# Prompt attention scores: two matmuls over stacked high and low keys in place of three

## The chip, the cores and the metric

The kernel runs on one core of a Trainium2 chip. The metric is the device time of one execution in microseconds; three timed runs of the kernel before gave a median of 902.18 us. The engines are named as in the profile: PE is TensorE (matmuls and turns), ACT is ScalarE, DVE is VectorE, POOL is GpSimd, SP issues most of the loads.

## What is computed

One layer of a streaming encoder for a prompt of 512 rows and a sample of 64 rows with 1024 cached keys. The change touches the attention with forgetting: 8 heads of 64 features, causal.

```python
def one_block(args):
    qblk, cblk, pblk = args
    s = jnp.einsum('bqhd,bkhd->bhqk', qblk, k).astype(jnp.float32) * scale
    s = s + (cblk[:, :, :, None] - ck_t[:, :, None, :])
    causal = pblk[:, None] >= k_pos[None, :]
    s = jnp.where(causal[None, None], s, -jnp.inf)
    p = jax.nn.softmax(s, axis=-1)
    return jnp.einsum('bhqk,bkhd->bqhd', p.astype(v.dtype), v)
```

Around it stand the input projection `h @ w_in` (pool inputs u, q, k, v, forget logits), a pooling mixer, the output projection, cross-attention into 256 memory tokens, and a convolutional feed-forward layer.

## The kernel before

**Precision.** A matmul operand of type fp32r holds the high part of an fp32 value; the kernel keeps a low part beside it (value less high part) and forms each product as high x high + high x low + low x high, three matmuls.

**Layout of queries and keys.** A pair of heads shares the 128 partitions (rows): the even head's 64 features lie in rows 0 to 63, the odd head's in rows 64 to 127. `k_hi` and `k_lo` hold the pair's keys so, 512 prompt and 64 sample columns. `q_hi` and `q_lo` hold the queries of the two heads in column ranges of their own, with zeros in the other head's rows (line 775 clears both tiles once). So a matmul over all 128 rows with one head's queries as weights gives that head's scores alone.

**Steps.** The attention stage is one loop of steps over all engines, 4 pairs (j) of 11 entries (e): entries 0 to 3 are the even head's four blocks of 128 queries (128, 256, 384 and 512 keys), 4 to 7 the odd head's, 8 and 9 the sample of both heads over two blocks of 512 cached keys, and 10 the sample over its own 64 keys. At step s, PE forms the scores of entry s (lines 1978 to 1992; the bank is one of two, so it waits until DVE has taken the scores of two steps before), turns the probabilities of entry s - 3 (line 2011; at steps 2 and 5 of a pair also half of the cached keys, line 2000), does one to four units of the input projection for the next pair (line 2028; eight units make half of the 576 columns of q or of k), and multiplies the values for entry s - 4 (lines 2047 and 2056). DVE adds the decay and takes the minimum (lines 1567 and 1578), ACT forms the exponential (1085; for the sample 1089, once all three sample entries have been taken), and ACT and DVE evict the turned probabilities as high and low parts (`pt`, through the helpers at 944 and 441), the cached keys (`kc_hi`, `kc_lo`) and the outputs (`o_aux`, 1611 to 1620).

**The eviction of the next pair's queries and keys.** When a half of the projection is complete, `finish_half` stands first in the following step: on ACT the high parts (`q_hi`, or `k_hi` and the full keys `k_new` for the output), on DVE, which waits for the last of these, the low parts. The halves come at steps 2 (first half of q), 5 (second of q), 8 (first of k) and 10 (second of k). In pairs 0 to 2 they belong to the next pair; in pair 3 the projection makes pool inputs instead, which DVE alone copies. The first pair's queries and keys are evicted whole before the loop, in `finish_q` and `finish_k`.

**Order.** Each engine runs its queue in order. ACT also rounds the weights (line 432), copies `b_hi` and `vc_both` at step 6, and DVE or POOL form the low parts of weights. Step e = 0 of the next pair waits for the low parts of its keys (`acc_free`).

Of the kernel before, what the change touches and what calls it, by code (L numbers as in the profile page):

```python
# [22 lines left out]
F32R = mybir.dt.float32r  # L23
X = mybir.AxisListType.X
P = 128
# [16 lines left out]
def build(nc, a, o):  # L42
# [3 lines left out]
    T = TP + TS  # L46
# [70 lines left out]
    with ctx:  # L117
# [59 lines left out]
        q_hi = place("q_hi", [P, 2, 2 * T], F32R)  # L177
        q_lo = place("q_lo", [P, 2, 2 * T], F32R)
        Q_AT = (0, T + TS)
        k_hi = place("k_hi", [P, 2, T], F32R)  # L180
        k_lo = place("k_lo", [P, 2, T], F32R)
        k_new = place("k_new", [P, PAIRS, T])
        RUN, ROW = [0, 2, 4, 7], 7
        decay_p = place("decay_p", [P, 2, ROW + NT, P])
# [207 lines left out]
        def by_half(x):  # L392
            return x.rearrange("p (h t) -> p h t", h=2)
# [121 lines left out]
        def half_task(i):  # L515

            n, half = W_QK + 2 + i // 2, i % 2
            return n, half, (n - W_QK) // 2, (n - W_QK) % 2

        def query_pieces(q, acc, half):  # L520

# [414 lines left out]
        def _(act):  # L936
# [6 lines left out]
            def copy(out, x, scale=1.0):  # L943
                return nc.scalar.activation(out, x, ACT.Copy, scale=scale)  # L944
# [86 lines left out]
            copy(hi_slots(own_both[:]), by_head(vs_sum[:]), scale)  # L1031
            copy(v_out[0:TS, NT, :], vs_sum[:], scale).then_inc(v_copied, 1)

            def finish_q(j):

                n, b, acc = W_QK + 2 * j, j % 2, ACC[0]
                act.wait_ge(weight_used, n + 1)
                if j >= 2:
                    act.wait_ge(scores_done, ENTRIES * (j - 1))
                copy(by_half(q_hi[0:DH, b, 0:T]), halves(acc[0:DH]), QSCALE)  # L1040
                for d, x in second_head(q_hi[DH:P, b], acc[DH:P]):
                    ins = copy(d, x, QSCALE)
                ins.then_inc(qk_hi_ready, 1)

            def finish_k(j):
                n, b, acc = W_QK + 2 * j + 1, j % 2, ACC[j == 0]
                act.wait_ge(weight_used, n + 1)
                copy(by_half(k_hi[:, b, :]), halves(acc))
                copy(by_half(k_new[:, j, :]), halves(acc)).then_inc(qk_hi_ready, 1)

            def finish_half(i):

                n, half, j, keys = half_task(i)
                if n >= W_U:
                    return
                b, acc = j % 2, ACC[0]
                if half == 0:
                    act.wait_ge(half_done, i // 2 + 1)
                else:
                    act.wait_ge(weight_used, n + 1)  # L1060
                if keys:
                    c = slice(half * H, half * H + H)
                    copy(k_hi[:, b, c], acc[:, half, 0:H])
                    ins = copy(k_new[:, j, c], acc[:, half, 0:H])
                else:
                    if j >= 2:
                        act.wait_ge(scores_done, ENTRIES * (j - 1))
                    for d, x in query_pieces(q_hi[:, b], acc, half):
                        ins = copy(d, x, QSCALE)
                ins.then_inc(half_hi_ready, 1)  # L1070
# [274 lines left out]
        def _(dve):  # L1345
# [93 lines left out]
            def value_low(t):  # L1439
# [28 lines left out]
            scaled_minus(lo_slots(own_both[:]), by_head(vs_sum[:]), stat[0:TS, 48 + NT:49 + NT],  # L1468
                         f32(hi_slots(own_both[:]))).then_inc(v_free, 1)

            def finish_q(j):
                b, acc = j % 2, ACC[0]
                dve.wait_ge(qk_hi_ready, 2 * j + 1)
                scaled_minus(by_half(q_lo[0:DH, b, 0:T]), halves(acc[0:DH]), QSCALE, by_half(f32(q_hi[0:DH, b, 0:T])))
                for (d, x), (hi, _) in zip(second_head(q_lo[DH:P, b], acc[DH:P]), second_head(q_hi[DH:P, b], acc[DH:P])):
                    ins = scaled_minus(d, x, QSCALE, f32(hi))
                ins.then_inc(acc_free, 1)

            def finish_k(j):
                b, acc = j % 2, ACC[j == 0]  # L1480
                dve.wait_ge(qk_hi_ready, 2 * j + 2)
                minus(by_half(k_lo[:, b, :]), halves(acc), by_half(f32(k_hi[:, b, :]))).then_inc(acc_free, 1)

            def finish_half(i):

# [11 lines left out]
                else:  # L1497
                    dve.wait_ge(half_hi_ready, i + 1)
                    if keys:
                        c = slice(half * H, half * H + H)  # L1500
                        ins = minus(k_lo[:, b, c], acc[:, half, 0:H], f32(k_hi[:, b, c]))
                    else:
                        for (d, x), (hi, _) in zip(query_pieces(q_lo[:, b], acc, half), query_pieces(q_hi[:, b], acc, half)):
                            ins = scaled_minus(d, x, QSCALE, f32(hi))
# [363 lines left out]
        def _(pe):  # L1868
# [98 lines left out]
            for s in range(STEPS):  # L1967
                j, e = divmod(s, ENTRIES)
                if s < N_ENTRIES:
# [9 lines left out]
                    if e < 2 * NT:  # L1979
                        c = Q_AT[e // NT] + e % NT * P  # L1980
                        c = slice(c, c + P)
                        for q, kk in ((q_hi, k_hi), (q_hi, k_lo), (q_lo, k_hi)):
                            ins = mm(bank[:, 0:w], q[:, b, c], kk[:, b, 0:w], start=(q is q_hi and kk is k_hi), stop=(q is q_lo))  # L1983
                    elif e < ENTRIES - 1:
                        c = slice((e - 2 * NT) * 512, (e - 2 * NT) * 512 + 512)
                        pe.wait_ge(turn_ready, TURN[("K", j, 1)] + 1)
                        for q, kk in ((q_hi, kc_hi), (q_hi, kc_lo), (q_lo, kc_hi)):
                            ins = mm(bank, q[:, b, TP:TP + P], kk[:, c], start=(q is q_hi and kk is kc_hi), stop=(q is q_lo))
                    else:
                        for q, kk in ((q_hi, k_hi), (q_hi, k_lo), (q_lo, k_hi)):  # L1990
                            ins = mm(bank[:, 0:TS], q[:, b, TP:TP + P], kk[:, b, TP:T], start=(q is q_hi and kk is k_hi), stop=(q is q_lo))
                    ins.then_inc(scores_done, 1)
                for t in turns_of(s):
                    what = TURNS[t]
# [397 lines left out]
```

## Time and profile before

| | us |
|---|---|
| three timed runs, median (lowest to highest) | 902.18 (901.16 to 902.34) |
| profiled execution, time | 902.74 |
| its span | 901.0 |
| PE busy | 863.4 (96%) |
| DVE busy | 520.1 (58%) |
| ACT busy | 369.2 (41%) |
| attention loop, four pairs of about 30 us | 68 to about 198 |

The busy share of PE is a mean over stages. A profile's chain of waits names, at each moment, the engine that ended last; a row of the timeline carries in brackets how long its engine was idle before it and for whom it waited. Matmuls overlap, so their cost in a row of them is the distance between two starts, not the duration shown. All times below are from the start of the span.

### The profile page before, as it was taken

The numbers are of one execution on the slowest core, as the hardware profiler recorded it, in microseconds if no ns is written. First come the engines' busy times: TensorE is split into PE (matmuls) and PEld (weight loads), VectorE is DVE, ScalarE is ACT, GpSimd is POOL, SyncE is SP. The second block draws the span as 40 slices with busy tenths as digits, with TensorE's granted clock in tenths as the row PEclk, the third lists the DMA queues.
The fourth block names the chain that finished last, engine by engine and source line by source line (L and its number), as shares of the span: only waits on it lengthen the run. The fifth ranks groups of instructions, "written<-read, shape, count | busy, mean of one in ns | idle before, by whom it ended". The sixth has DMA issues, their size and how long they took to land.

```text
span 901.0 us, 16114 instructions
## 1 busy us (share of the span) xinstructions
PE 863.4 (96%) x6155; PEld 831.8 (92%) x6155; DVE 520.1 (58%) x944; ACT 369.2 (41%) x597; POOL 105.3 (12%) x176
## 2 busy tenths in 40 slices
PE   6989999989999999999999999999999999999996
PEld 4888988978997899989999999999999999999996
DVE  2885767667665566565667555423565642455634
ACT  6575666536435553352443333211333321233314
POOL 5014566443000020000000000000000000000000
PEclk9999999979999999999999999999999999999998
DMA  6256434217327543110332322323223323232222
GB/s 206 87 174 171 119 103 110 61 36 251 98 86 273 178 117 117 48 48 25 92 95 71 93 85 78 88 75 91 72 70 93 93 70 93 71 93 70 60 81 107
DMA packets 116507, 91.22 MB, mean 101 GB/s; under 512 B 3136, under 2 KB 107798, under 8 KB 116211
## 3 DMA queue, kind: packets, MB, share of 16 engines
q1 hardware_dynamic: 111331, 73.51, 27.1%
q0 software_dynamic: 5136, 17.17, 6.4%
q8 instruction: 26, 0.43, 0.2%
q14 instruction: 14, 0.11, 0.0%
HBM read 81.32 MB, written 9.35 MB: 101 GB/s over the span
## 4 chain that ended last, share of the span: by engine, by line
PE 82%; DVE 8%; ACT 4%; DMA 3%; issue 3%; SPq 0%; POOL 0%; DVEq 0%; ACTq 0%
PE ps L411 61%; PE ps L2028 3%; PE ps L1901 3%; PE ps L2172 3%; PE ps L2228 2%; PE ps L2178 1%; PE ps L2257 1%; PE ps L2278 1%; PE ps L2011 1%; PE ps L1983 1%; DMA x_tok<-in_x_sample 1%; DMA kc_raw<-in_cache_fox_k 1%; DMA w_raw<-in_w_mk 1%; DVE y_tok L1862 1%; DVE w_lo L437 1%
## 5 line engine op out<-in xcount | busy, mean ns | idle before, releaser
L437 DVE TENSOR_TENSOR w_lo<-w_raw,w_hi 128x1024 fp32r<-128x1024 f32 x103 | 126.8, 1231 | 172.8 <-ACT w_hi L432 171.0
L411 PE MATMUL ps<-a_hi,w_hi 128*128 128x288 f32 x896 | 193.5, 298 | 3.0 <-DVE w_lo L437 0.9
L411 PE MATMUL ps<-a_hi,w_lo 128*128 128x288 f32 x896 | 192.4, 296 | 0.0
L411 PE MATMUL ps<-a_lo,w_hi 128*128 128x288 f32 x896 | 192.3, 296 | 0.0
L432 ACT ACTIVATE w_hi<-w_raw 128x1024 fp32r<-128x1024 f32 x109 | 115.1, 1056 | 187.9 <-PE ps L411 179.1
L411 PEld LDWEIGHTS ps<-a_hi,w_hi 128*128 128x128 f32 x896 | 144.8, 189 | 4.3 <-issue 2.2
L411 PEld LDWEIGHTS ps<-a_hi,w_lo 128*128 128x128 f32 x896 | 144.8, 189 | 0.0
L411 PEld LDWEIGHTS ps<-a_lo,w_hi 128*128 128x128 f32 x896 | 144.7, 189 | 0.0
L411 PE MATMUL ps<-b_hi,w_hi 128*128 128x288 f32 x576 | 123.9, 297 | 1.0 <-DVE b_lo L444 1.0
L411 PE MATMUL ps<-b_hi,w_lo 128*128 128x288 f32 x576 | 123.4, 296 | 0.0
L411 PE MATMUL ps<-b_lo,w_hi 128*128 128x288 f32 x576 | 123.3, 296 | 0.0
L411 PEld LDWEIGHTS ps<-b_hi,w_hi 128*128 128x128 f32 x576 | 92.7, 189 | 1.5 <-DVE b_lo L444 1.3
L411 PEld LDWEIGHTS ps<-b_hi,w_lo 128*128 128x128 f32 x576 | 92.8, 189 | 0.0
L411 PEld LDWEIGHTS ps<-b_lo,w_hi 128*128 128x128 f32 x576 | 92.8, 189 | 0.0
L931 POOL DMA_DIRECT2D out_conv_state_prompt<-conv_tok x1 | 0.6, 567 | 423.3 <-ACT conv_tok L944 423.3
L2028 PE MATMUL ps<-a_hi,w_hi 128*128 128x288 f32 x128 | 41.7, 326 | 0.0
L1317 ACT ACTIVATE conv_a<-gate,par 128x578 f32<-128x578 f32 x22 | 19.2, 873 | 50.7 <-DVE par L1821 50.7
L2028 PE MATMUL ps<-a_lo,w_hi 128*128 128x288 f32 x128 | 38.3, 299 | 0.0
L2028 PE MATMUL ps<-a_hi,w_lo 128*128 128x288 f32 x128 | 38.2, 298 | 0.0
L441 DVE TENSOR_TENSOR pt<-ps,pt 128x512 fp32r<-128x512 f32 (+4 forms) x44 | 22.0, 499 | 16.8 <-ACT pt L944 16.6
L944 ACT ACTIVATE pt<-ps 128x512 fp32r<-128x512 f32 (+4 forms) x44 | 19.8, 450 | 28.1 <-PE ps L2011 19.1
L1322 ACT ACTIVATE silu<-conv_a 128x578 f32<-128x578 f32 x22 | 15.2, 689 | 38.4 <-DVE conv_a L1831 38.4
(374 smaller groups left out, 1386.1 us busy)
## 6 DMA issues: line engine op xcount, KB each, us to landing
w_raw<-in_w_up SPq DMA_DIRECT2D x44, 512.0 KB, 3.8
w_raw<-in_w_down SPq DMA_DIRECT2D x16, 512.0 KB, 3.8
w_raw<-in_w_in SPq DMA_DIRECT2D x15, 512.0 KB, 4.1
w_raw<-in_w_o SPq DMA_DIRECT2D x8, 512.0 KB, 3.9
w_raw<-in_w_mq SPq DMA_DIRECT2D x8, 512.0 KB, 3.8
w_raw<-in_w_mo SPq DMA_DIRECT2D x8, 512.0 KB, 3.8
w_raw<-in_w_mk SPq DMA_DIRECT2D x6, 512.0 KB, 4.1
w_raw<-in_w_down SPq DMA_DIRECT2D x8, 384.0 KB, 3.4
```

Of the source, the lines that this page charges most:

```text
L411: mm = nc.tensor.matmul(acc[:, h, 0:H], w[slot][:, c], x[:, k, h * H:h * H + H], start=(k == first and w is w_hi and x is x_hi), stop=(k = ...
L432: nc.scalar.activation(w_hi[slot][:], w_raw[slot][:], ACT.Copy).then_inc(weight_hi_ready, 1)
L437: nc.vector.tensor_tensor(w_lo[slot][:], w_raw[slot][:], w_hi[slot][:].bitcast(F32), ALU.subtract).then_inc(weight_lo_ready, 1)
L441: return nc.vector.tensor_tensor(out, x, hi, ALU.subtract)
L944: return nc.scalar.activation(out, x, ACT.Copy, scale=scale)
L1317: nc.scalar.activation(conv_a[:, 2:TE], gate[:, 2:TE], ACT.Identity, bias=par[:, 3:4], scale=par[:, 2:3]).then_inc(conv_first, 1)
L1322: nc.scalar.activation(silu[:, 0:TE - 2], conv_a[:, 2:TE], ACT.Silu).then_inc(silu_ready, 1)
L1862: nc.vector.scalar_tensor_tensor(y_tok[0:r, t, :].rearrange("p (b c) -> p b c", b=2), final_bank(t)[0:r], stat[0:r, 56 + t:57 + t], g_fina ...
L1901: ins = mm(b, flat_a[x][:, k * T + t * P:k * T + t * P + P], w[n % 2][:, c], start=(k == 0 and x == 0 and w is w_hi), stop=(k == KT - 1 an ...
L2028: ins = mm(ACC[0][:, half, 0:H], w[n % 2][:, k * P:k * P + P], x[:, k, half * H:half * H + H], start=(k == 0 and w is w_hi and x is a_hi), ...
L2172: ins = mm(banks[t][:, h], x[:, k, t * P:t * P + P], w_hi[slot][:, h * 512:h * 512 + 512], start=(k == 0 and x is mem_hi), stop=False)
L2228: ins = mm(out, flat_b[x][:, col:col + P], kk[:, int(s == SAMPLE), k, :], start=(f == 0 and x == 0 and kk is mk_hi), stop=(f == 1 and x == 1))
```

## The change

Keys of the prompt are laid out per head: `k_both[:, b, h, :]` holds head h's high keys in that head's own 64 rows and its low keys in the other 64 rows. The high queries of a head now stand in both halves of the rows, so that one matmul of `q_hi` with `k_both` gives high x high + high x low; `q_lo`, whose other half is still zero, gives low x high with the same keys. The sample's own 64 keys keep the old layout in `k_own` and its three matmuls; the cached keys are as before. On ACT a second copy of each query piece and split key pieces are added, on DVE split key pieces. The tiles take the same room as before.

```diff
-        k_hi = place("k_hi", [P, 2, T], F32R)
-        k_lo = place("k_lo", [P, 2, T], F32R)
+        k_both = place("k_both", [P, 2, 2, TP], F32R)
+        k_own = place("k_own", [P, 2, 2, TS], F32R)
...
+        def key_pieces(acc, half):
+
+            w = H if half == 0 else TP - H
+            return slice(half * H, half * H + w), [(h, slice(h * DH, h * DH + DH), slice(DH - h * DH, P - h * DH), acc[h * DH:h * DH + DH, half, 0:w])
+                                                   for h in range(2)]
...
+            def second_copy(b, acc, half):
+
+                c, heads = key_pieces(acc, half)
+                for h, _, other, x in heads:
+                    copy(q_hi[other, b, Q_AT[h] + c.start:Q_AT[h] + c.stop], x, QSCALE)
+
+            def keys_high(b, acc, half):
+
+                c, heads = key_pieces(acc, half)
+                for h, own, _, x in heads:
+                    ins = copy(k_both[own, b, h, c], x)
+                return copy(k_own[:, b, 0, :], acc[:, 1, TP - H:H]) if half else ins
...
                 copy(by_half(q_hi[0:DH, b, 0:T]), halves(acc[0:DH]), QSCALE)
+                for half in range(2):
+                    second_copy(b, acc, half)
...
-                copy(by_half(k_hi[:, b, :]), halves(acc))
+                keys_high(b, acc, 0)
+                keys_high(b, acc, 1)
                 copy(by_half(k_new[:, j, :]), halves(acc)).then_inc(qk_hi_ready, 1)
...
-                    copy(k_hi[:, b, c], acc[:, half, 0:H])
+                    keys_high(b, acc, half)
                     ins = copy(k_new[:, j, c], acc[:, half, 0:H])
                 else:
                     if j >= 2:
                         act.wait_ge(scores_done, ENTRIES * (j - 1))
+                    second_copy(b, acc, half)
                     for d, x in query_pieces(q_hi[:, b], acc, half):
                         ins = copy(d, x, QSCALE)
...
+            def keys_low(b, acc, half):
+
+                c, heads = key_pieces(acc, half)
+                for h, own, other, x in heads:
+                    ins = minus(k_both[other, b, h, c], x, f32(k_both[own, b, h, c]))
+                return minus(k_own[:, b, 1, :], acc[:, 1, TP - H:H], f32(k_own[:, b, 0, :])) if half else ins
...
-                        c = slice(half * H, half * H + H)
-                        ins = minus(k_lo[:, b, c], acc[:, half, 0:H], f32(k_hi[:, b, c]))
+                        ins = keys_low(b, acc, half)
...
-                        for q, kk in ((q_hi, k_hi), (q_hi, k_lo), (q_lo, k_hi)):
-                            ins = mm(bank[:, 0:w], q[:, b, c], kk[:, b, 0:w], start=(q is q_hi and kk is k_hi), stop=(q is q_lo))
+                        for q in (q_hi, q_lo):
+                            ins = mm(bank[:, 0:w], q[:, b, c], k_both[:, b, e // NT, 0:w], start=(q is q_hi), stop=(q is q_lo))
```

The order of instructions at three places. ACT from the end of step 7 to the first copy of step 8 (the end of one pair's prompt entries, with the first half of the next pair's keys), before:

```order
L1085 ACTIVATE prob_p,fox_stat<-prob_p,fox_stat 128x512 [waits scores_taken]
L432 ACTIVATE w_hi_51<-w_raw_49 128x1024 [waits weight_used,weight_landed0]
L944 ACTIVATE k_hi<-ps 128x288 [waits half_done]
L944 ACTIVATE k_new<-ps 128x288
L944 ACTIVATE pt<-ps 128x2x128 [waits pv_done,turn_done]
```

and now:

```order
L1108 ACTIVATE prob_p,fox_stat<-prob_p,fox_stat 128x512 [waits scores_taken]
L432 ACTIVATE w_hi_51<-w_raw_49 128x1024 [waits weight_used,weight_landed0]
L950 ACTIVATE k_both<-ps 64x288 [waits half_done]
L950 ACTIVATE k_both<-ps 64x288
L950 ACTIVATE k_new<-ps 128x288
L950 ACTIVATE pt<-ps 128x2x128 [waits pv_done,turn_done]
```

One copy of 128 rows has become two of 64 ahead of `k_new`, whose end releases DVE.

DVE at steps 9 and 10 of a pair (the score of the second block of cached keys, the second half of the next pair's keys, the sample's own score and its minimum), before:

```order
L1578 ISA prob_s,fox_stat<-ps,decay_s 128x512 [waits scores_done]
L1578 ISA fox_stat 128x1
L1590 RECIPROCAL fox_stat<-fox_stat 128x2 [waits exp_done]
L441 TENSOR_TENSOR pt<-ps,pt 128x3x128 [waits turn_hi_ready]
L441 TENSOR_TENSOR k_lo<-ps,k_hi 128x288 [waits half_hi_ready]
L1578 ISA prob_s,fox_stat<-ps,decay_s 128x64 [waits scores_done]
L1578 ISA fox_stat 128x1
L1583 TENSOR_REDUCE fox_stat<-fox_stat 128x1 [waits scores_taken]
```

and now:

```order
L1608 ISA prob_s,fox_stat<-ps,decay_s 128x512 [waits scores_done]
L1608 ISA fox_stat 128x1
L1620 RECIPROCAL fox_stat<-fox_stat 128x2 [waits exp_done]
L441 TENSOR_TENSOR pt<-ps,pt 128x3x128 [waits turn_hi_ready]
L441 TENSOR_TENSOR k_both<-ps,k_both 64x224 [waits half_hi_ready]
L441 TENSOR_TENSOR k_both<-ps,k_both 64x224
L441 TENSOR_TENSOR k_own<-ps,k_own 128x64
L1608 ISA prob_s,fox_stat<-ps,decay_s 128x64 [waits scores_done]
L1608 ISA fox_stat 128x1
L1613 TENSOR_REDUCE fox_stat<-fox_stat 128x1 [waits scores_taken]
```

Three subtractions stand in place of one ahead of the sample's last score.

ACT at step 2 of a pair (the first half of the next pair's queries, between the rounding of a weight tile and the cached keys) now:

```order
L432 ACTIVATE w_hi_52<-w_raw_50 128x1024 [waits weight_used,weight_landed1]
L950 ACTIVATE q_hi<-ps 64x288 [waits scores_done,half_done]
L950 ACTIVATE q_hi<-ps 64x288 x3
L950 ACTIVATE kc_hi<-ps 128x512 [waits scores_done,turn_done]
L950 ACTIVATE pt<-ps 64x128 [waits pv_done,turn_done]
```

Before, two copies of 64x288 stood there instead of four.

## Rows read from the trace of the kernel before

**Rows 1.** The page, part 1: busy us, share of the span, instructions.

```profile
PE 863.4 (96%) x6155; PEld 831.8 (92%) x6155; DVE 520.1 (58%) x944; ACT 369.2 (41%) x597; POOL 105.3 (12%) x176
```

**Rows 2.** Busy time by stage, one pair: us, engines' busy us, clock, DMA.

```profile
106.40:136.50 30.10, 28.67 (x215) 26.93 (x214) 20.45 (x65) 20.13 (x49) 18.13 (x30) 1.00 0.42 107
```

**Rows 3.** Chain of waits from 106 to 129: start, us, what the time went to.

```profile
113.28 0.23 PE ps L2069 x2
...
113.59 0.13 ACT pt L944
...
121.63 0.31 ACT k_new L944
...
121.97 0.06 DVE k_lo L441
...
126.40 0.17 DVE fox_stat L1583
```

**Rows 4.** Timeline of PE, the longest wait: start, us, instruction, idle before it.

```profile
128.03 0.63 PE L2011 MATMUL ps<-ident,prob_s 128*128 128x128 f32 x4 [1.14 <-ACT prob_s L1089]
```

**Rows 5.** Timeline of PE: second and third score matmul of 512, 128, 256 columns.

```profile
106.53 0.39 PE L1983 MATMUL ps<-k_lo,q_hi 128*128 128x512 f32 x1
106.76 0.40 PE L1983 MATMUL ps<-k_hi,q_lo 128*128 128x512 f32 x1
...
108.37 0.27 PE L1983 MATMUL ps<-k_lo,q_hi 128*128 128x128 f32 x1
108.48 0.28 PE L1983 MATMUL ps<-k_hi,q_lo 128*128 128x128 f32 x1
...
110.67 0.28 PE L1983 MATMUL ps<-k_lo,q_hi 128*128 128x256 f32 x1
110.79 0.28 PE L1983 MATMUL ps<-k_hi,q_lo 128*128 128x256 f32 x1
```

**Rows 6.** Timelines of ACT, DVE and PE at steps 2 and 3.

```profile
134.22 0.82 ACT L944 ACTIVATE q_hi<-ps 64x288 fp32r<-64x288 f32 x2
...
135.08 0.92 DVE L444 SCALAR_TENSOR_TENSOR q_lo<-ps,q_hi 64x288 fp32r<-64x288 f32 x2 [0.48 <-ACT q_hi L944]
...
136.51 0.69 DVE L441 TENSOR_TENSOR kc_lo<-ps,kc_hi 128x512 fp32r<-128x512 f32 x1
...
137.26 0.33 PE L2011 MATMUL ps<-ident,prob_p 128*128 128x128 f32 x1
```

**Rows 7.** Timelines of ACT and DVE, second key half; then a group by form.

```profile
123.16 0.41 ACT L944 ACTIVATE k_hi<-ps 128x288 fp32r<-128x288 f32 x1
123.47 0.41 ACT L944 ACTIVATE k_new<-ps 128x288 f32<-128x288 f32 x1
...
125.33 0.53 DVE L441 TENSOR_TENSOR pt<-ps,pt 128x384 fp32r<-128x384 f32 x1
125.78 0.44 DVE L441 TENSOR_TENSOR k_lo<-ps,k_hi 128x288 fp32r<-128x288 f32 x1
126.15 0.21 DVE L1578 CUSTOM_DVE_ANT_0 prob_s<-ps,decay_s 128x64 f32<-128x64 f32 x1
...
L444 DVE SCALAR_TENSOR_TENSOR q_lo<-ps,q_hi 64x224 fp32r<-64x224 f32 x1 | 0.4, 395 | 0.0
```

**Rows 8.** Timelines of ACT and DVE at step 5.

```profile
113.59 0.49 ACT L944 ACTIVATE pt<-ps 128x384 fp32r<-128x384 f32 x1 [1.44 <-PE ps L2069]
...
114.12 0.56 DVE L441 TENSOR_TENSOR pt<-ps,pt 128x384 fp32r<-128x384 f32 x1 [0.74 <-ACT pt L944]
```

**Rows 9.** Timeline of PE at the first pair's start.

```profile
67.98 0.30 PE L1983 MATMUL ps<-k_hi,q_hi 128*128 128x128 f32 x1 [2.90 <-DVE k_lo L441]
...
75.52 0.66 PE L2000 MATMUL ps<-ident,kc_raw 128*128 128x128 f32 x4 [1.38 <-DMA kc_raw<-in_cache_fox_k]
```

**Rows 10.** Busy time by stage (columns as in rows 2), stretches of low clock.

```profile
69.00:72.50 3.50, 3.50 (x18) 3.50 (x17) 1.45 (x7) 0.54 (x3) 2.20 (x5) 0.52 0.91 212
...
185.20:195.40 10.20, 8.96 (x39) 8.32 (x39) 5.83 (x19) 2.84 (x5) 6.04 (x5) 0.50 0.17 47
```

More of the change, by code:

```diff
@@ L1481, in finish_k @@
                 dve.wait_ge(qk_hi_ready, 2 * j + 2)
-                minus(by_half(k_lo[:, b, :]), halves(acc), by_half(f32(k_hi[:, b, :]))).then_inc(acc_free, 1)
+                keys_low(b, acc, 0)
+                keys_low(b, acc, 1).then_inc(acc_free, 1)
             def finish_half(i):
@@ L1989, in _ @@
                     else:
-                        for q, kk in ((q_hi, k_hi), (q_hi, k_lo), (q_lo, k_hi)):
-                            ins = mm(bank[:, 0:TS], q[:, b, TP:TP + P], kk[:, b, TP:T], start=(q is q_hi and kk is k_hi), stop=(q is q_lo))
+                        for q, low in ((q_hi, 0), (q_hi, 1), (q_lo, 0)):
+                            ins = mm(bank[:, 0:TS], q[:, b, TP:TP + P], k_own[:, b, low, :], start=(q is q_hi and low == 0), stop=(q is q_lo))
                     ins.then_inc(scores_done, 1)
```

## The prediction

> **What bounds the kernel now.** I read the page's busy shares first, then the busy times of the attention stage by pair of heads, then the chain of waits inside one pair, then the single instructions of ACT and DVE that stand in that chain. TensorE (PE) is busy 96% of the span [rows 1], which invites the sum "fewer matmuls, less time". The change touches only the attention stage, 76 to 195 us, four pairs of about 30 us. In the pair at 106.4 PE is busy 28.67 of 30.10 us, DVE 20.45, ACT 20.13 [rows 2]. But the chain of waits says that a pair has two halves with different limits [rows 3]. From the turn of the sample's probabilities at 128.03 round to the end of step 5 (113.51 in the pair shown) the chain lies on PE. Then ACT takes over at 113.59, hands to DVE and back, and PE is reached again only at 128.03: 14.4 of 30.1 us belong to ACT and DVE. There PE stands still for 1.14 us, waiting for the exponential of the sample [rows 4]. In this half a matmul less is worth nothing, and every instruction more on ACT or DVE moves the end.
>
> **What it removes.** One of three matmuls in each of the eight prompt entries of a pair, 32 in all. Start to start, with the next matmul waiting for nothing, the one removed takes 0.23 us at 512 columns, 0.12 at 256 and 0.11 at 128 [rows 5]; for 384 I take 0.17, halfway between 256 and 512. That is 2 x 0.63 = 1.26 us per pair, 5.0 us for four. Only the entries in the PE half count: steps 1 to 5 (256, 384, 512, 128 and 256 columns), 0.75 us per pair. Steps 6 and 7 lie under the ACT and DVE chain, and step 0 stands just before the wait at 128.03.
>
> **What it adds.** ACT and DVE evict by halves of 288 columns, in step order. The pieces of 64 rows cost about what 128 rows cost, since a row's time goes with its columns: k_hi of 128 rows and 288 columns takes 0.41 us [rows 7], q_hi of 64 rows and 288 columns 0.41 [rows 6]. So a split piece is a piece added. And the pieces do not overlap: two q_hi pieces, rows 0 to 63 and 64 to 127, take 0.82 us end to end, two q_lo pieces 0.92 [rows 6], while k_new starts 0.31 us after k_hi and the sample's score 0.37 us after k_lo [rows 7], each before its predecessor has ended. I take 0.42 us for a further ACT piece of 288 columns and 0.46 for a DVE one.
>
> *First query half, step 2.* Two second copies go ahead of the two old pieces on ACT: 2 x 0.42 = 0.84. Behind them on ACT waits kc_hi, and DVE waits for the last piece with q_lo, then the score of step 2, then kc_lo. In the pair at 136 ACT goes into q_hi without an idle moment before it, DVE from q_lo through to kc_lo, which ends at 137.20, and PE's next turn starts at 137.26 [rows 6]: this side chain already meets PE exactly. So PE is late by 0.84 less the one entry saved ahead of the chain (step 1, 0.12): +0.72. The savings of steps 2 and 3 vanish in that wait. Steps 4 and 5 then give back 0.11 + 0.12: +0.49 at the end of step 5.
>
> *Second query half, step 5.* Two more copies on ACT, under 0.42 each. ACT stands idle 1.44 us before the next pt copy, waiting for PE [rows 8]; that covers ACT. DVE comes to q_lo 0.8 us later and has 0.74 us idle before its own pt step of that moment [rows 8], and PE by then runs 0.49 us late itself. Cost 0; uncovered it would be up to 0.84.
>
> *First key half, step 8.* On ACT two pieces of 64x288 stand in place of one of 128x288 ahead of k_new: 0.84 against 0.31, +0.53. k_new ends at 121.94 and DVE starts k_lo at 121.97 [rows 3], so this goes straight into the chain. DVE then has two pieces, 0.92 against 0.37: +0.55.
>
> *Second key half, step 10.* ACT's two extra pieces are covered: ACT leaves this half at 123.88, DVE comes to k_lo at 125.78 [rows 7]. DVE's own three pieces are not: the chain lies on DVE from 121.97 to the minimum at 126.40 [rows 3], for which ACT's exponential waits, and k_lo stands ahead of the sample's last score. Two of 64x224 at 0.40 and one of 128x64 at about 0.14 more, with no overlap ahead (0.07), make 1.03 against 0.37 [rows 7]: +0.67.
>
> So a pair that carries the next pair's keys through this chain adds 0.53 + 0.55 + 0.67 = 1.75 us to PE's longest wait.
>
> **The sum.** Pairs 1 and 2: 0.49 + 1.75 = 2.24 each. Pair 0 also evicts the next pair's queries and keys, but starts otherwise. Before it, the first keys go from one piece to five on DVE; PE's first score waits 2.90 us for k_lo and, a few us on, 1.38 us for the cache's keys [rows 9]. The delay, 1.2 us on ACT and some 1.6 on DVE, hides in part under the second wait, in part it comes out again as a later score of steps 2 and 5. Bounds: -0.46 + 1.75 = 1.29 (all hidden, steps 3 to 5 saved) and 2.24 (as in the other pairs). I take 1.8, about the middle, since no row tells more. Pair 3 evicts no queries or keys: only the 0.75 us are saved there. Together 1.8 + 4.48 - 0.75 = 5.5. The profiled execution took 902.74 us (span 901.0, the rest lies around it): 908.3 us. The median before, 902.18, is 0.6 lower; the forecast compares with both as about +0.6%.
>
> The overlap is the term least shown: no row before has a DVE subtraction that reads rows 0 to 63 and writes rows 64 to 127, as the key pieces do. If the new pieces overlapped as k_hi and k_new do, the terms would be 0.62 for the queries and 0.31, 0.37 and 0.45 for the keys, 1.40 per pair, 0.67 for pair 0, and 2.7 us in all: 905.4. I stay near the rows of 64 rows each, which show the same alternation of rows.
>
> The Trainium skill ("VectorE: DVE Perf Modes", section "Two Vector instructions with no wait between them") says that an instruction whose input or output starts in another quarter of the partitions than the last one's starts only when all earlier ones have finished. By that rule the keys' pieces never overlap, and the sum stays 5.5; without it, it would be the 2.7 above. The q_lo rows agree with it (0.92 for two of 0.45 to 0.46).
>
> The Trainium skill ("ScalarE: Activation LUTs", section "Rules for kernel authors") budgets about 0.3 us per ACTIVATE and 0.83 ns per element, which for a 288-column piece is an estimate of 0.54 us. By it the two query pieces of pairs 1 and 2 and the key piece of pairs 0 to 2 would cost 0.12 us more each, seven in all, and the sum would be 6.3. The rows show 0.41, and I keep them.
>
> **Rivals.**
> (a) *The copies hide.* ACT and DVE idle about 10 us of each pair [rows 2], and if the order of waits shifts so that the pieces fall into these gaps, PE alone counts and all 32 matmuls come off: 902.74 - 5.0 = 897.7; if only the PE half gains, 4 x 0.75 = 3.0 off, 899.7. It decides if PE's wait of 1.14 us does not grow. Against it: the pieces stand in the very instructions that the chain runs through. Chance 0.08.
> (b) *A draw.* The pieces overlap as in the lower bound, and the first pair hides all, and PE's turn at step 3 has more slack than the 0.06 us shown: then 3 x 1.13 for the keys less 4 x 0.75 is +0.4, 903.1. Chance 0.09.
> (c) *The clock falls in the new waits.* PE's granted clock drops to half (1.2 GHz) twice in this stage, once about 1 us after the wait of 2.90 us, for some 3.5 us (0.52 there), and once for 10.2 us [rows 9, 10]. PE's idle time in a pair would be 32.34 - (28.67 - 1.26) = 4.9 us instead of 1.4, some 1.2 of it at step 3 and the rest near the end. A fall of the shorter kind costs (1 - 0.52) x 3.5 = 1.7 us where PE sets the pace: 910.0 for one, 913.4 for one in each of three pairs. For it: the stretch ahead of a fall was one of waiting. Against it: the waits of 1.14 us caused none, and the new ones stand apart. It could also go the other way, if the fall at 185.2 is missed because its wait comes at another moment. Chance 0.26 for one or more falls.
>
> **How the numbers follow.** My forecast, without a new fall, has 0.57; (c) 0.26; (b) 0.09; (a) 0.08. A measurement of this kernel can tell about 0.2% (1.8 us) from no change. Slower by more than that: 0.57 + 0.26 = 0.83, with a little of the forecast's lower end lost and of (b) won. The range runs from 904.6, below the overlapped bound, to 911.6, two falls; it leaves out (a), (b) and three falls.
>
> **What would show it.** Right: two score matmuls per prompt entry; PE's wait before the sample's turn grown from 1.14 us, with DVE's key pieces and ACT's exponential ahead of it; a new wait of PE for kc_lo at step 3; about 32.3 us per pair for the pairs at 106.4 and 136.5, and less than before in the last. DVE's 64x288 key pieces at 0.44 to 0.47 us, start to start the same. Wrong: a pair of 30 us or less; key pieces that start 0.3 us apart; PE running through step 3 without a wait; or an added delay in a later stage, which the change does not touch.

## The result: slower by 1.4%, and the profile after

The changed kernel took 914.17 us in the median of four runs (913.25 to 914.73), the kernel before 901.67 us beside it; the ratio is 1.0140, with a 95% interval from 1.0128 to 1.0152. That is 12.5 us more, where the forecast was 5.5 more (908.3 us, range 904.6 to 911.6). The sign was right, the size was not. The profiled execution took 914.66 us, its span is 912.7 us.

The first part of the page, which answers to [rows 1]:

```profile
PE 862.8 (95%) x6123; PEld 829.7 (91%) x6123; DVE 524.3 (57%) x957; ACT 378.9 (42%) x626; POOL 105.2 (12%) x176
```

PE has the 32 matmuls less, ACT has 29 and DVE 13 instructions more. PE is busy as long as before (863.4 us) although it does less: matmuls at half clock take longer, and the next view shows them. It gives busy times by stage (columns as in [rows 2]; after PE's, PEld's, DVE's, ACT's and POOL's busy times come the granted clock, DMA share and GB/s). I cut the attention stage at the turns of the sample's probabilities, and ahead of the first of them where PE ends its last projection (first score less its wait: 67.98 - 2.90 = 65.08 in [rows 9], 65.09 before rounding). The kernel before:

```profile
65.09:97.93 32.84, 27.44 (x192) 26.21 (x192) 20.91 (x63) 19.71 (x46) 16.84 (x27) 0.95 0.62 158
97.93:128.03 30.10, 28.67 (x214) 26.93 (x214) 20.46 (x64) 20.14 (x50) 18.14 (x29) 1.00 0.42 108
128.03:158.19 30.16, 28.67 (x214) 26.94 (x214) 20.45 (x64) 20.10 (x50) 18.14 (x29) 1.00 0.40 106
158.19:189.93 31.74, 28.48 (x201) 26.65 (x202) 21.85 (x64) 17.02 (x41) 18.69 (x24) 0.93 0.24 65
```

The changed kernel, and below it the four stretches of half clock (1.2 of 2.4 GHz) in this stage and just behind it:

```profile
65.79:102.17 36.38, 28.38 (x183) 26.23 (x183) 23.18 (x70) 23.37 (x57) 17.02 (x28) 0.91 0.59 147
102.17:134.57 32.40, 27.79 (x206) 25.68 (x206) 21.60 (x67) 22.60 (x57) 17.97 (x29) 1.00 0.38 99
134.57:168.52 33.95, 29.29 (x205) 27.18 (x206) 21.62 (x67) 22.59 (x57) 18.08 (x29) 0.95 0.35 95
168.52:200.80 32.28, 27.52 (x195) 25.93 (x195) 21.58 (x64) 16.94 (x41) 18.70 (x24) 0.92 0.22 59
69.50:76.32 6.82, 6.02 (x25) 6.05 (x26) 3.50 (x11) 1.99 (x5) 4.31 (x8) 0.50 0.94 250
134.35:137.76 3.41, 3.19 (x14) 3.22 (x15) 2.15 (x6) 1.55 (x5) 3.04 (x6) 0.50 0.02 5
168.48:171.90 3.42, 3.38 (x15) 3.41 (x16) 2.15 (x6) 1.39 (x4) 3.04 (x6) 0.50 0.06 11
199.20:206.03 6.83, 5.27 (x24) 5.21 (x24) 2.73 (x7) 2.27 (x4) 3.50 (x3) 0.50 0.00 0
```

| stretch | before | after | difference | forecast |
|---|---|---|---|---|
| up to the end of PE's last projection | 65.09 | 65.79 | +0.70 | 0 |
| pair 0 | 32.84 | 36.38 | +3.54 | +1.8 |
| pair 1 | 30.10 | 32.40 | +2.30 | +2.24 |
| pair 2 | 30.16 | 33.95 | +3.79 | +2.24 |
| pair 3 | 31.74 | 32.28 | +0.54 | -0.75 |
| behind (span less last turn) | 711.1 | 711.9 | +0.8 | 0 |

Pair 1, the only one that runs at full clock (1.00), is the forecast to 0.06 us. The excess lies where the clock is low: the start, where the low stretch of 3.4 us [rows 10] has become 6.8, and pairs 2 and 3, where two new ones of 3.4 us stand. The one at the end of pair 3 was there before, and is now shorter (6.8 for 10.2 us). The 0.70 us ahead of pair 0 are no effect of the change that I can show: in the profiled executions of all kernels below, this first stretch took 64.99 to 66.11 us with the new keys and 64.40 to 66.02 with the old.

The timeline of PE in the changed kernel, its main waits up to the first of the two new falls (start, us, instruction, idle before it and what ended it):

```profile
70.30 0.45 PE L2013 MATMUL ps<-k_both,q_hi 128*128 128x128 f32 x1 [4.50 <-DVE k_own L441]
...
112.12 0.33 PE L2041 MATMUL ps<-ident,prob_p 128*128 128x128 f32 x1 [1.23 <-DVE kc_lo L441]
...
129.27 0.50 PE L2077 MATMUL ps<-pt,v_both 128*128 128x256 f32 x2 [1.24 <-DVE pt L441]
...
132.91 0.30 PE L2013 MATMUL ps<-k_both,q_hi 128*128 128x128 f32 x1 [0.53 <-DVE fox_stat L1608]
...
134.57 0.66 PE L2041 MATMUL ps<-ident,prob_s 128*128 128x128 f32 x2 [1.24 <-ACT prob_s L1112]
```

The first waits 4.50 us where it waited 2.90 [rows 9]. The second is the forecast's new wait for kc_lo at step 3. The last is the wait of 1.14 us of [rows 4], but it grew by 0.10 us only, as it does without any new key piece (1.25 us, in the two-matmul runs below). The key pieces' 1.75 us stand in the two waits ahead of it: for a `pt` piece that DVE makes behind the first key pieces (129.27), and for the next pair's first scores (132.91). By the code those wait for the last low key piece, `k_own`, which ends at 132.77; the view names the DVE instruction that ended just after it. What stands behind these waits, in the same stretch on ACT and DVE:

```profile
108.25 1.66 ACT L950 ACTIVATE q_hi<-ps 64x288 fp32r<-64x288 f32 x4
...
125.97 0.80 ACT L950 ACTIVATE k_both<-ps 64x288 fp32r<-64x288 f32 x2
...
109.94 0.92 DVE L444 SCALAR_TENSOR_TENSOR q_lo<-ps,q_hi 64x288 fp32r<-64x288 f32 x2 [1.31 <-ACT q_hi L950]
...
127.22 0.92 DVE L441 TENSOR_TENSOR k_both<-ps,k_both 64x288 fp32r<-64x288 f32 x2 [2.70 <-ACT k_new L950]
...
131.74 0.79 DVE L441 TENSOR_TENSOR k_both<-ps,k_both 64x224 fp32r<-64x224 f32 x2
```

These are the forecast's pieces at its durations: 0.415 us for a query piece on ACT (0.42 taken), 0.46 for a key piece on DVE (0.46), 0.40 for one of 224 columns (0.40). No two of them overlap: taken one by one, each starts 0.01 us after the one before it has ended.

### The profile page after: what moved, and what is told of

It is laid out like the page before. It is cut to its first block, busy times and chain, and to the rows that moved or that the text cites. A ratio compares the mean times of both kernels' runs of the same rounds, so it can differ in the third digit from the quotient of the medians.

```text
span 912.7 us, 16092 instructions
## 1 busy us (share of the span) xinstructions
PE 862.8 (95%) x6123; PEld 829.7 (91%) x6123; DVE 524.3 (57%) x957; ACT 378.9 (42%) x626; POOL 105.2 (12%) x176
## 4 chain that ended last, share of the span: by engine, by line
PE 81%; DVE 9%; ACT 4%; issue 3%; DMA 2%; SPq 0%; ACTq 0%; DVEq 0%
PE ps L411 61%; PE ps L2058 4%; PE ps L1931 3%; PE ps L2202 2%; PE ps L2258 2%; PE ps L2287 1%; PE ps L2308 1%; PE ps L2041 1%; DMA x_tok<-in_x_sample 1%; PE ps L2208 1%; DVE w_lo L437 1%; ACT w_hi L432 1%; DMA w_raw<-in_w_mk 1%; PE ps L2013 1%; DVE y_tok L1892 1%
## 5 line engine op out<-in xcount | busy, mean ns | idle before, releaser
L950 ACT ACTIVATE a_hi<-gained 128x576 f32 x16 | 11.0, 687 | 47.6 <-DVE gained L1711 47.6
```

## The experiments

Two theories stood against each other. **Clock:** the chain on ACT and DVE costs the 5.5 us of the forecast, and what is beyond it is PE at half clock behind its new waits. **Chain:** ACT and DVE set the pace whatever the clock does, and some of the forecast's pieces were sized too small. Times below are medians, ratios go to the kernel before on the same chip, with a 95% interval.

### Keeping PE busy in its new waits

At the start:

```diff
                     else:
                         pe.wait_ge(gate_dve, 3)
+                    if s == 0:
+                        for i in range(17):
+                            mm(SC[:, 1], a_hi[:, 0, 0:P], a_hi[:, 0, 0:512], start=True, stop=True)
```

> The changed kernel with 17 matmuls of 512 columns (their output is read by nobody) put into TensorE's wait before the first prompt scores. In the changed kernel TensorE waits 4.47 us there, then runs at a granted clock of 0.5 from 69.50 to 76.32, and turns the first cache keys at 77.08; before the change they were turned at 75.52, when they had landed. Theory (the clock's falls make up what the forecast lacks): no fall at the start, the cache keys turned at about 75.5 again, 1.5 us less than the changed kernel: 912.7 us. Rival (the rest is delay of ScalarE's and VectorE's chain in the first pair, and the low clock lies under it): no gain, 914.2 us, with the fall gone all the same.

911.70 us, ratio 1.0112 (1.0098 to 1.0127), 2.5 us less than the changed kernel's 1.0140 (0.28% of 901.6). The profiled execution (908.4 us span) by stage:

```profile
65.35:98.92 33.57, 29.11 (x199) 26.24 (x199) 22.87 (x70) 23.37 (x57) 16.83 (x27) 1.00 0.67 160
```

With the clock at 1.00 the first pair takes 33.57 us instead of 36.38: the fall at the start cost 2.8 us, more than the 1.5 expected. Counted from the pair's start, the first turn of the cache's keys comes 1.7 us earlier than in the changed kernel, so that was not all that the fall delayed. The profiled execution is the fastest of the four and has the highest mean clock (0.989; the others 0.986).

Before the sample's turns:

```diff
+                if e == 0 and 1 <= j < PAIRS:
+                    for i in range(9):
+                        mm(ACC[0][:, 0, H:512], a_hi[:, 0, 0:P], a_hi[:, 0, 0:512 - H], start=False, stop=False)
                 for t in turns_of(s):
```

> The changed kernel with 9 matmuls of 224 columns (output read by nobody) put before the turn of the sample's probabilities in pairs 1 to 3, where TensorE waits 1.2 us. The changed kernel has half clock at 134.35 to 137.76 and at 168.48 to 171.90, right behind these waits. Theory (clock): both falls go, 1.55 + 1.28 = 2.8 us less than the changed kernel, 911.4 us; the pair from 134.5 falls from 33.95 to 32.4 us and the last one from 32.3 to 31. Rival (the chain sets these pairs whatever the clock): the falls go, the pairs stay at 33.9 and 32.3, 914.2 us or up to 1 us more where the added matmuls stand in the way.

909.80 us, ratio 1.0087 (1.0074 to 1.0100), 0.53% or 4.8 us less than the changed kernel:

```profile
102.32:134.70 32.38, 28.82 (x214) 26.68 (x215) 21.60 (x67) 22.61 (x57) 18.10 (x29) 1.00 0.37 99
134.70:167.19 32.49, 28.86 (x215) 26.71 (x215) 21.62 (x67) 22.61 (x57) 18.19 (x30) 1.00 0.38 99
167.19:197.92 30.73, 26.04 (x195) 24.38 (x195) 21.59 (x64) 16.94 (x41) 18.64 (x24) 0.97 0.23 62
```

Pair 2 goes from 33.95 to 32.49, pair 3 from 32.28 to 30.73: 1.46 + 1.55 = 3.0 us for the two falls, with the same work on ACT and DVE. Pair 1, which had no fall, stays. The chain theory's "falls go, pairs stay" is refuted. Another 1.2 us lie behind the attention stage, 710.7 us in this profiled execution (908.6 - 197.92) and 711.9 in that of the changed kernel, in which a weight landed late there:

```profile
331.32 1.06 ACT L432 ACTIVATE w_hi<-w_raw 128x1024 fp32r<-128x1024 f32 x1 [3.89 <-DMA w_raw<-in_w_mq]
```

This wait of ACT (3.1 to 4.0 us) stands in the profiled executions of all four kernels with two score matmuls and no added ones, that is in the changed kernel and in the three of the square below. It stands in none of the other eight. So it may belong to the change. But there is one profiled execution of each kernel, no run takes the wait alone away, and its cause stays open.

Both sets of matmuls together:

> The changed kernel with both sets of added matmuls, at the start and before the sample's turns of pairs 1 to 3. Theory (clock): the two gains add, 1.5 + 2.8 = 4.3 us, 909.9 us, 1.6 above the forecast of 908.3 that had no new falls. Rival (chain): 914 us.

908.47 us, ratio 1.0068 (1.0053 to 1.0084), where 909.9 was expected; single runs lie between 905.55 and 910.27. The slowest two had a mean clock of 0.989, the fastest two 0.994. The profiled one (910.25) is near the top and shows where its clock was lost:

```profile
110.39:113.80 3.41, 3.41 (x16) 3.41 (x17) 1.72 (x7) 1.66 (x7) 0.52 (x1) 0.50 0.76 198
144.53:147.94 3.41, 3.41 (x18) 3.41 (x17) 1.72 (x7) 1.84 (x8) 0.30 (x1) 0.50 0.62 181
```

With the other waits filled, the clock falls behind the one that was left, the wait for kc_lo at step 3, in pairs 1 and 2, which take 33.9 us each.

### The chain's pieces, one at a time

Four kernels make a square: the changed kernel has the second query copies and the split keys; the next three have neither, only the keys, only the queries. All have two matmuls.

Neither (the kernel before less one matmul):

```diff
-                        for q, kk in ((q_hi, k_hi), (q_hi, k_lo), (q_lo, k_hi)):
+                        for q, kk in ((q_hi, k_hi), (q_lo, k_hi)):
```

> The kernel before, without the matmul of high queries by low keys in every prompt entry: the scores lack that product. Nothing else is changed, so this is the saving alone. Step theory: only the entries in TensorE's half of a pair count, 4 x 0.75 = 3.0 us less, 898.7 us; the pair from 97.9 goes from 30.1 to about 29.35. Rival: all 32 matmuls count, 5.0 us less, 896.7. Third possibility: TensorE's earlier arrival only lengthens its waits for VectorE, which end when they did, 901.7.

900.75 us, ratio 0.9991 (0.9983 to 1.0000): 0.8 us less, where 3.0, 5.0 or nothing were expected. The stage rows of pairs 1 to 3, and PE's new wait in pair 1:

```profile
97.53:127.25 29.72, 27.42 (x206) 25.75 (x206) 20.44 (x64) 20.03 (x50) 18.12 (x29) 1.00 0.39 108
127.25:157.05 29.80, 27.48 (x205) 25.81 (x206) 20.44 (x64) 20.01 (x50) 18.14 (x29) 1.00 0.41 108
157.05:188.04 30.99, 26.56 (x194) 24.67 (x195) 21.57 (x64) 16.93 (x41) 18.73 (x24) 0.96 0.27 66
```

```profile
106.63 0.33 PE L2011 MATMUL ps<-ident,prob_p 128*128 128x128 f32 x1 [0.39 <-DVE kc_lo L441]
```

The removal of all these matmuls, at no other price, is worth 0.37 us in pairs 1 and 2 and 0.75 in pair 3 (all of it ahead of the wait for `pt` there, at full clock in both kernels). My expectation took 0.75 for each pair and forgot what the prediction had said: PE meets DVE exactly at step 3, so that the savings of steps 2 and 3 go into a wait (0.39 us), and only steps 1, 4 and 5 count, 0.35 us. This run is also the ceiling of the idea as the steps are ordered here: with evictions for nothing it gains 0.1%. The late weight is in this execution too, and the time behind the stage is 0.8 us longer than in the kernel before (711.9 against 711.1).

Only the keys (the changed kernel without its second copies):

```diff
-                for half in range(2):
-                    second_copy(b, acc, half)
...
                     if j >= 2:
                         act.wait_ge(scores_done, ENTRIES * (j - 1))
-                    second_copy(b, acc, half)
```

> The changed kernel without the second copies of the high queries; the rows that they would fill hold nothing of use, so the scores of the prompt are not the reference's. What is left is the two matmuls and the keys in two halves of the rows. By the terms of the prediction, in the pairs from the second sample's turn on that have no fall of the clock: 29.75 us (the period of the kernel before without its third matmul) + 1.75 for the keys = 31.5 us, and TensorE's wait of 1.22 us for the cache's low keys at step 3 shrinks to the 0.39 that the kernel before without its third matmul shows. Rival (the wait before the sample's turn is no sum of pieces, ScalarE's exponential or the values set it): 32.4 us as in the changed kernel. The whole: about 904 us with no new fall of the clock, 1.5 more for each.

909.06 us, ratio 1.0077 (1.0064 to 1.0091). That is above the 904 that I gave for no new fall, and the profiled execution has the fall of 6.8 us at the start (2.8 us by the run above) and a new one of 3.4 us behind pair 2 (1.5 us): 908.3 with both. Pairs 1 and 2, at full clock, and the new fall, then PE's wait at step 3 and its waits at the ends of the two pairs:

```profile
99.93:131.52 31.59, 27.63 (x206) 25.80 (x206) 21.64 (x67) 21.08 (x53) 18.06 (x29) 1.00 0.37 102
131.52:163.16 31.64, 27.60 (x206) 25.76 (x206) 21.64 (x67) 21.08 (x53) 18.13 (x29) 1.00 0.39 102
...
163.70:167.12 3.42, 3.42 (x17) 3.42 (x16) 1.91 (x6) 1.09 (x3) 2.59 (x5) 0.50 0.18 37
```

```profile
109.04 0.33 PE L2038 MATMUL ps<-ident,prob_p 128*128 128x128 f32 x1 [0.39 <-DVE kc_lo L441]
...
126.21 0.50 PE L2074 MATMUL ps<-pt,v_both 128*128 128x256 f32 x2 [1.79 <-DVE pt L441]
...
131.52 0.63 PE L2038 MATMUL ps<-ident,prob_s 128*128 128x128 f32 x4 [1.25 <-ACT prob_s L1109]
...
157.85 0.50 PE L2074 MATMUL ps<-pt,v_both 128*128 128x256 f32 x2 [1.87 <-DVE pt L441]
...
163.16 0.63 PE L2038 MATMUL ps<-ident,prob_s 128*128 128x128 f32 x4 [1.25 <-ACT prob_s L1109]
```

The keys cost 31.59 - 29.72 = 1.87 and 31.64 - 29.80 = 1.84 us, 1.75 expected, and the wait at step 3 is the 0.39 us of the run without them: what the changed kernel waits there beyond it belongs to the queries.

Only the queries (the kernel before with second copies and two matmuls):

```diff
+                for half in range(2):
+                    second_copy(b, acc, half)
...
+                    second_copy(b, acc, half)
                     for d, x in query_pieces(q_hi[:, b], acc, half):
...
-                        for q, kk in ((q_hi, k_hi), (q_hi, k_lo), (q_lo, k_hi)):
-                            ins = mm(bank[:, 0:w], q[:, b, c], kk[:, b, 0:w], start=(q is q_hi and kk is k_hi), stop=(q is q_lo))
+                        for q in (q_hi, q_lo):
+                            ins = mm(bank[:, 0:w], q[:, b, c], k_hi[:, b, 0:w], start=(q is q_hi), stop=(q is q_lo))
```

> The kernel before with the second copies of the high queries and two matmuls per prompt entry, the keys evicted as before in whole pieces of 128 rows; the queries meet the wrong rows of the keys, so the scores of the prompt are not the reference's. By the terms of the prediction: 29.75 + 0.84 for the first query half = 30.6 us for the second and third pair, TensorE's wait at step 3 about 1.2 us, its wait before the sample's turn 1.2 us; the whole about 903.3 us. Rival (ScalarE's copies hide, or cost a second time in the second query half): 29.8, or 31.4.

902.00 us, ratio 0.9994 (0.9985 to 1.0004), no difference; 903.3 was expected. Pairs 1 and 2 are as expected (30.6); the miss is elsewhere, in pairs 0 and 3, which take 31.78 and 30.82 us.

```profile
97.08:127.64 30.56, 27.61 (x206) 25.68 (x206) 20.41 (x64) 21.70 (x54) 18.11 (x29) 1.00 0.40 106
127.64:158.29 30.65, 27.64 (x205) 25.71 (x206) 20.43 (x64) 21.70 (x54) 18.14 (x29) 1.00 0.40 105
```

```profile
107.02 0.33 PE L2026 MATMUL ps<-ident,prob_p 128*128 128x128 f32 x1 [1.23 <-DVE kc_lo L441]
```

The copies of the first query half cost 30.56 - 29.72 = 0.84 and 30.65 - 29.80 = 0.85 us, and those of the second half nothing: these pairs carry both, and the sum is that of the first. PE waits 1.23 us for kc_lo, 0.84 more than without the copies.

### The chain without the clock

To compare both kernels with no fall inside pairs 1 to 3, the inherited fall of pair 3 had to go too. In the kernel before, PE stands still for 2.09 us there, waiting for a pt piece that DVE makes behind a w_lo (2.05 us at 181.85):

```profile
185.26 0.80 PE L2047 MATMUL ps<-pt,v_both 128*128 128x256 f32 x2 [2.09 <-DVE pt L441]
```

The edit moves this w_lo:

```diff
-                n = weights_after(s)
+                n = weights_after(s) if s != N_ENTRIES - 4 else None
+                if s == N_ENTRIES - 1:
+                    n = W_U + 2
```

> The kernel before with one VectorE instruction moved: in the last pair the low half of a weight (2.05 us at 181.85) is made at the end of step 10 instead of step 7. In the kernel before TensorE waits 2.09 us at 183.2 for what stands behind it, and the granted clock is 0.5 from 185.18 to 195.42. Theory (such a wait brings the fall, and the fall costs where TensorE sets the pace): the wait and the fall go, the sample's turn comes about 2 us earlier and the work behind it loses 2.7 us of half clock, less 0.6 for the weight that now comes later: about 897.6 us. Rival (TensorE has slack there, the next waits eat it): 901.6.

The second kernel is the changed one with this move, both sets of added matmuls, and a third:

```diff
+                if e == 3 and j in (1, 2):
+                    for i in range(9):
+                        mm(ACC[0][:, 1, H:512], a_hi[:, 0, 0:P], a_hi[:, 0, 0:512 - H], start=False, stop=False)
```

> The changed kernel with added matmuls in every new wait of TensorE (at the start, before the sample's turns of pairs 1 to 3, at step 3 of pairs 1 and 2) and with the weight's low half of the last pair moved as in the run beside it. No fall of the clock is expected in the whole stage, so that against the kernel before with the same move the difference is the chain's alone: theory (the forecast's chain, 5.5 us, less what the cache's keys hide in the first pair): 4.5 to 5.5 us more than that one, about 902.5 us if that one takes 897.6. Rival (the chain costs what the whole change costs, 12 us): 909 us or more.

The first took 901.75 us, ratio 0.9995 (0.9986 to 1.0004), the second 907.29 us, ratio 1.0050 (1.0036 to 1.0064). The difference is 5.5 us by the medians, 5.0 by the ratios, known to about 1.5 us: near the forecast's chain, with the falls inside pairs 1 to 3 taken away in both, and far from 12. The four pairs of the first kernel, which keeps its short fall at the start, and the four of the second:

```profile
64.40:96.10 31.70, 27.37 (x191) 26.15 (x192) 20.67 (x63) 19.69 (x46) 17.00 (x27) 0.95 0.63 164
96.10:126.21 30.11, 28.68 (x213) 26.96 (x214) 20.47 (x64) 20.13 (x50) 18.12 (x29) 1.00 0.38 107
126.21:156.40 30.19, 28.70 (x214) 26.96 (x214) 20.47 (x64) 20.12 (x50) 18.19 (x29) 1.00 0.40 106
156.40:185.40 29.00, 26.80 (x202) 25.36 (x202) 19.79 (x63) 17.07 (x41) 16.57 (x23) 1.00 0.21 54
```

```profile
66.11:99.79 33.68, 30.72 (x208) 27.28 (x208) 22.87 (x70) 23.38 (x57) 17.00 (x28) 1.00 0.65 159
99.79:132.17 32.38, 29.79 (x224) 27.82 (x224) 21.60 (x67) 22.61 (x57) 18.04 (x29) 1.00 0.38 100
132.17:164.63 32.46, 29.84 (x224) 27.86 (x224) 21.61 (x67) 22.59 (x57) 18.17 (x30) 1.00 0.36 99
164.63:192.57 27.94, 25.68 (x194) 24.32 (x195) 19.59 (x63) 16.92 (x41) 16.47 (x23) 1.00 0.19 50
```

Pair by pair the second takes 1.98, 2.27 and 2.27 us more and 1.06 less, 5.5 in all. The added matmuls (PE's counts in pairs 1 and 2 are 224, against 206 in the changed kernel) cost the pairs nothing, since they stand in waits.

The first of the two missed its 897.6. Its last pair did become shorter, 29.00 us instead of 31.74, but PE's timeline shows where that went:

```profile
188.65 0.85 PE L411 MATMUL ps<-a_hi,w_hi 128*128 128x288 f32 x2 [2.62 <-DVE w_lo L437]
```

The moved instruction now stood behind the addition of the outputs, which waits for ACT, and the wait of 2.09 us came back as one of 2.62 us ahead of the next projection.

### A version that beats both

The same move with w_lo ahead of the outputs' addition, not behind it:

```diff
+                if s == N_ENTRIES - 1:
+                    dve.wait_ge(weight_lo_ready, W_U + 2)
+                    rest_of_weights(dve, W_U + 2, W_U % 2)
                 out = output_after(s)
...
-                n = weights_after(s)
+                n = weights_after(s) if s != N_ENTRIES - 4 else None
```

> The kernel before with the low half of the last pair's weight made in step 10 ahead of the addition of the outputs, not behind it. Behind it (the run with that one move) the weight began at 187.04, and TensorE, free at 186.03, waited 2.62 us for it: the 2.75 us that the last pair had gained were lost there. Here it can begin at 184.5 and end at about 186.1. Theory: the wait at the projection goes, the gain of the last pair stays, 2 to 2.5 us less than the kernel before, about 900 us, or 898 if the fall of the clock goes too. Rival (the outputs and the pooled sums behind set the next wait): 902 as with the first move.

898.84 us, ratio 0.9964 (0.9951 to 0.9978), 3.2 us less than the kernel before (2.7 by the medians).

```profile
157.79:186.77 28.98, 26.79 (x201) 25.35 (x202) 20.65 (x64) 17.06 (x41) 16.55 (x23) 1.00 0.20 53
188.40:191.80 3.40, 3.40 (x17) 3.34 (x17) 1.22 (x4) 0.00 (x0) 2.57 (x3) 0.50 0.54 154
```

```profile
187.59 0.53 PE L411 MATMUL ps<-a_hi,w_hi 128*128 128x288 f32 x2 [0.19 <-DVE w_lo L437]
```

The last pair takes 28.98 us, the wait at the projection is 0.19 us, and of the fall of 10.2 us [rows 10] 3.4 are left. It has three matmuls and the old layout.

With matmuls added at the start as well:

```diff
...
+                    if s == 0:
+                        for i in range(11):
+                            mm(SC[:, 1], a_hi[:, 0, 0:P], a_hi[:, 0, 0:512], start=True, stop=True)
```

> The same move, and 11 matmuls of 512 columns (output read by nobody) in TensorE's wait of 2.90 us before the first scores of the kernel before, so that its clock does not fall to half at 69.1 to 72.5. Theory: 1.4 us less than without them where the cache's keys have landed in time, nothing where TensorE waits 1.4 us for them: 0 to 1.4 us less than the run beside it, about 899 us. Rival: the added matmuls delay the first scores, 1 us more.

900.77 us, ratio 0.9980 (0.9967 to 0.9992), runs from 897.50 to 902.00; no gain over the run beside it, but 1.9 us more by the medians, where 0 to 1.4 less was expected. In the profiled execution (900.85 us, mean clock 0.994) the fall at 69 us was gone, but PE came to the cache's keys earlier than they had landed, and the clock fell there:

```profile
75.74 0.66 PE L2006 MATMUL ps<-ident,kc_raw 128*128 128x128 f32 x4 [2.18 <-DMA kc_raw<-in_cache_fox_k]
```

```profile
76.34:79.75 3.41, 3.41 (x15) 3.01 (x13) 1.37 (x4) 1.31 (x3) 0.00 (x0) 0.50 0.98 223
```

The two fastest executions, 897.50 and 898.17 us, had a mean clock of 0.998; they are not profiled.

## Why the prediction had the sign right and the size wrong

*What bounds the kernel: right.* The half of a pair that [rows 3] gives to ACT and DVE took the whole cost of the key pieces, step 3 that of the queries, and the fewer matmuls gained next to nothing.

*What is removed: right.* The prediction credited 0.35 us in pairs 1 and 2 and 0.75 in pair 3; the two-matmul run shows 0.38, 0.36 and 0.75.

*What is added: right to 0.1 us.* First query half 0.84 forecast, 0.84 and 0.85 measured; second query half 0 and 0; keys 1.75 and 1.84 to 1.87. The pair that carries both: 2.24 and 2.30. (One term was added up wrong without effect: 0.80 + 0.14 + 0.07 for the second key half is 1.01, not 1.03, so +0.64 and not +0.67.) The overlapped case (1.40) is refuted: two key pieces take 0.92 us end to end on DVE. The rule of the Trainium skill that the prediction named for this ("VectorE: DVE Perf Modes", section "Two Vector instructions with no wait between them") holds here. The estimate of 0.54 us for a piece, from the Trainium skill ("ScalarE: Activation LUTs", section "Rules for kernel authors"), was too high: four take 1.66 us. That row of the Trainium skill gives its 0.3 us for an ACTIVATE whose bias is a `[128,1]` pointer operand; these copies have no such bias, so it does not cover them, and the prediction was right to keep its own rows.

*Where PE waits: half right.* The wait at step 3 came, 1.23 us. The wait before the sample's turn was to grow by the keys' time; it went from 1.14 to 1.24 us, and the keys' time stands ahead of it, in the waits for `pt` at 129.27 (1.24) and for the next pair's first scores at 132.91 (0.53). For the end of the pair this is the same, for the clock I can't say.

*Pair 0: the size depends on the cache's keys.* 1.8 was taken. At full clock the changed kernel needs 33.57 and 33.68 us for it. That is 0.7 to 0.8 more than the profiled execution of the kernel before (32.84), in which PE waits 1.38 us for the keys [rows 9], and 1.9 to 2.0 more than the kernel before with the moved weight, where they came earlier and pair 0 took 31.70 us. Both of these have the short fall in pair 0. So 1.8 is near what the chain adds there, but it was a middle between two bounds and no working of this pair: luck in part.

*Pair 3: right, a little better.* -0.75 forecast, 30.73 - 31.74 = -1.01 with its new fall removed. The two small misses, here and in pair 0, cancel in the chain's 5.5.

*The step that failed is rival (c), the clock.* It was seen and priced nearly right for a short fall (1.7 us; 1.46 and 1.55 measured), but got 0.26, with the argument that waits of 1.14 us had caused no fall and the new ones stand apart. The changed kernel has four waits of over 0.5 us in a pair where there was one, PE's idle time in pair 1 is 32.40 - 27.79 = 4.6 us, and the ends of two of the first three pairs were followed by a fall. And the rival looked at the pairs alone: the start's wait was to grow from 2.90 to 4.5 by the prediction's own figure for DVE (1.6 us later), and its fall became twice as long; without it pair 0 is 2.8 us shorter. The sum from the runs: 5.5 for the chain (the two kernels without falls in pairs 1 to 3), 2.8 for the start, 3.0 for pairs 2 and 3, 11.3 of the 12.5 us. The 5.5 is known to about 1.5 us, so the rest of 1.2 us need not be anything else; the late weight, behind which the profiled execution is 0.8 us longer, may be part of it. The range ended at 911.6 because it allowed two falls in the pairs and none at the start.

## What to carry to other kernels

A PE that is busy 96% of the span still has places where a matmul less is worth nothing: find the waits that PE meets exactly, and count only what is saved between one of them and the next. When a change adds waits to PE, price them twice, once as idle time and once as the work at half clock behind them, and treat an existing fall as something that can grow (3.4 to 6.8 us here). And when an instruction is moved out of a wait, look at what stands ahead of it in its new place: the same move gave nothing behind the outputs' addition and 0.36% ahead of it.

## What the runs showed of the hardware that was not expected

- Equal waits are not followed alike. In the run with only the keys, PE waits 1.79, 0.53 and 1.25 us at the end of one pair and the next runs at 1.00; 31.6 us later it waits 1.87, 0.53 and 1.25, and the clock is 0.50 from 163.70 to 167.12. So these waits make a fall possible and do not settle it; what does, no run here shows. The stretches at half clock inside the attention stage lasted 3.4, 6.8 or 10.2 us in all kernels here.
- A fall that is prevented in one wait can come in the next: at step 3 once the other waits were filled (110.39 and 144.53), and behind the 2.18 us for the cache's keys once the start was filled (76.34).
- Matmuls whose output nobody reads, put into waits of TensorE, won back 2.8 us in pair 0 and 3.0 in pairs 2 and 3 of the changed kernel without delaying the pairs. At the start of the kernel before they won nothing in the median.
- The same w_lo of 128x1024 on DVE, 1.23 us in the mean of the page, took 2.05 us at 181.85 in the kernel before, beside POOL's pooled sums (1.21 us from 181.60 and 2.06 from 182.89), and 1.55 and 1.72 in the two places that it was moved to, also beside such sums. No run takes the sums away, so that they are the cause is not shown.
